# A two-layer hybrid diffusion step: channel-major residual and norm, a reordered low-rank stage, 14 convolution taps on VectorE

### Which function is being tuned?

```
h   = rms_norm(x, norm_w) * (1 + scale) + shift     # shift, scale, gate = silu(cond) @ w_ada + b_ada
A   = attention(low-rank q, low-rank k and v, shared rotary key; latents also read cached keys) * silu(g_a)
B   = b_gate * dwconv3(c_gate * x_conv) * silu(g_b)
C   = multiscale_pool(x_pool) * silu(g_c)
D   = silu(layer_norm(dwconv31(glu))) * silu(g_d)
out = sum_i sigmoid(merge_logits_i) * (branch_i @ w_bproj_i)     # all inputs from one projection h @ w_in
x   = x + gate * (out @ w_out)
y   = rms_norm(x, final_norm_w) after layer 2;  the context's compressed kv and raw key are outputs too
```

### What was edited?

Tensors in DRAM that carry tokens (`x`, `scr`, `cache`, `y`, `kv_o`) are turned on the host or kept with channels on partitions; the norm squares 128x512 tiles, adds them on VectorE and sums over partitions by one product with ones; the output product takes weights as the stationary side; `ga` (the gate of A) moves into the low-rank stage; attention keeps one more score tile in work and a second buffer for group 0; 17 diagonal products and 14 VectorE steps make the convolution; the modulation's turns come later; the final norm of group 1 reads the tiles that are still in SBUF.

```diff
-    xin = [di("x0", [TG[0], D]), di("x1", [TG[1], D])]
-    cache = di("cache", [2, 256, 320])
+    xin = [di("x0", [D, TG[0]]), di("x1", [D, TG[1]])]
+    cache = di("cache", [2, 320, 256])
-    w_out = di("w_out", [2, 4, 128, 16 * 512])
+    w_out = di("w_out", [2, 16, 128, 16 * 128])
-    kv_os = [do("kv_o0", [4, 2, 256, 320]), do("kv_o1", [2, 2, 256, 320])]
+    kv_os = [do("kv_o0", [2, 320, TG[0]]), do("kv_o1", [2, 320, TG[1]])]
...
-        P_v = lambda i, n: vw(SCR + 43 * KB + (i % 4) * 2560, BF16, n)
+        P_v = lambda i, n: vw(SCR + 43 * KB + 512 + (i % 5) * 2560, BF16, n)
...
+        def norm_pieces(nxt, n):
+            if nxt == (0, 1):
+                return (2 * (n - 20), 2 * (n - 20) + 1) if 20 <= n < 28 else ()
+            if nxt == (1, 0):
+                return (2 * n, 2 * n + 1)
+            return (n // 2,) if nxt == (1, 1) and n % 2 == 0 else ()
+        def ga_share(gs, m):
+            f0, f1, fn = ga_parts(gs)
+            steps = 8 * gs.NH
+            return f1 + (fn - f1) * m // steps, f1 + (fn - f1) * (m + 1) // steps
+        def ga_parts(gs):
+            return (4, 8, 16) if gs.GEN else (2, 5, 8)
...
         def pe_program():
+            def ada_turn(la, nb, i):
+                key = ("adat", la, nb)
+                b = claim(key, dve_tile, key)
+                pe.wait_ge(dve_tile, ("ada", la, nb))
+                for j in range(4):
+                    ins = t.matmul(bk(b, j * 2, j * 2 + 2), lhsT=brow_v(i)[:, j * 128:(j + 1) * 128], rhs=ident2, start=True, stop=True)
+                ins.then_inc(*pe_tile.up(key))
+            def square_sum(src, made, key, freed):
+                pe.wait_ge(*made)
+                b = claim(key, act_tile, freed)
+                group(bk(b), [(ones, src)], key)
+            def group_sums(l, g):
+                for th in range(GS[g].NH):
+                    square_sum(os2_v(th), (dve_tile, (l, g, "os2", th)), (l, g, "rsum", th), (l, g, "rsq", th))
             def low_rank(l, g):
                 ...
-                for th in range(gs.NH):
-                    rms_sum(l, g, "q", 4, th)
+                if (l, g) != ORDER[0]:
+                    group_sums(*ORDER[ORDER.index((l, g)) - 1])
+                (ckv and kpe products, which stood behind the q products)
+                ga_units(0, f0)
+                for th in range(gs.NH):
+                    square_sum(sq_v(0) if th == 0 else sq_v(1), (dve_tile, (l, g, "qadd", th)), (l, g, "qsum", th), (l, g, "qrt", th))
+                for th in range(gs.NH):
+                    square_sum(ksq_v(th), (dve_tile, (l, g, "kadd", th)), (l, g, "ksum", th), (l, g, "krt", th))
+                ga_units(f0, f1)
                 ...
+                        ga_units(*ga_share(gs, h * gs.NH + th))
...
             def attention(l, g):
-                for i in range(n_it + 3):
-                    if 0 <= i - 3 < n_it:
-                        values(i - 3)
+                for i in range(n_it + 4):
+                    if i + 2 < n_it:
+                        scores(i + 2)
+                    if 0 <= i - 4 < n_it:
+                        values(i - 4)
                     if 0 <= i - 2 < n_it:
                         turn(i - 2)
-                    if i + 2 < n_it:
-                        scores(i + 2)
...
             def branch_d(l, g):
                 def stage1(c):
                 ...
                     for th in range(gs.NH):
                         proj(l, g, "gd", c, th, "act")
+                    if a:
+                        ada_turn(*a, 8 + c)
                 def stage2(c):
-                        group(hv(bk(b)), [(dg_v(c % 2, k), u[...]) for k in range(24)], key)
+                        group(hv(bk(b)), [(dg_v(c % 2, k), u[...]) for k in range(17)], key)
...
             def output(l, g):
-                        group(bk(b), [(mg_v(g, j, tt * 128, tt * 128 + 128), wslot(wl[j // 4])...) for j in range(16)], key)
-                        ... norm_back(*nxt, did - 1)
+                for j in range(16):
+                    w = wt(("wout", l, g, j))
+                    wv = wslot(w).rearrange("p (k m) -> p k m", k=16)
+                    for th in range(gs.NH):
+                        n = j * gs.NH + th
+                        key = (l, g, "o", n)
+                        b = claim(key, dve_tile, key)
+                        group(bk(b), [(wv[:, k, :], mg_v(g, k, th * 512, th * 512 + 512)) for k in range(16)], key)
+                        if nxt == (0, 1) and n == 18:
+                            square_sum(ns2_v(), (dve_tile, (0, 1, "ns2")), (0, 1, "nsum", 0), (0, 1, "nrt", 0))
...
         def act_program():
+            def norm_apply(l, g, m):
+                k, th = m % 16, m // 16
+                act.wait_ge(dve_tile, (l, g, "nx", m))
+                a.activation(out=hT_v(g, k, th * 512, th * 512 + 512), in_=nx_v(l, g, m), func=AF.Identity,
+                             bias=shift_c(l, g, k), scale=scale_c(l, g, k)).then_inc(*act_tile.up((l, g, "na", m)))
             def attention(l, g):
-                for i in range(n_it + 2):
+                for i in range(n_it + 3):
-                    j = i - 2
+                    j = i - 3
...
         def dve_program():
+            def norm_scale(l, g, m):
+                th = m // 16
+                dve.wait_ge(d_x[m % 16], (l, g, m if l + g else m % 16))
+                xv = nx_v(l, g, m)
+                tt_(xv, xv, rs_v(th * 512, th * 512 + 512), ALU.mult, (l, g, "nx", m))
             def branch_d(l, g):
-                        for k in range(24, 31):
+                        for k in range(17, 31):
             def output(l, g):
-                        tt_(yo_v(n), bk(bank_of[key]), gbc_v(cb * 512, cb * 512 + 512), ALU.mult, key)
-                        tt_(yo_v(n), yo_v(n), xres_v(r), ALU.add, (l, g, "yo", n))
+                    d.scalar_tensor_tensor(out=yo_v(l, g, n), in0=bk(bank_of[key]), scalar=gate_c(l, g, j), in1=xres_v(n), op0=ALU.mult, op1=ALU.add).then_inc(
+                        *dve_tile.up(key))
+                    if n >= 1:
+                        add_square(n - 1)
+                    for m in norm_pieces(nxt, n):
+                        norm_scale(*nxt, m)
...
         def sp_program():
             def output(l, g):
+                for n in range(4):
+                    res_load(n)
+                for m in range(min(ahead, 8)):
+                    norm_load(*nxt, m)
+                ...
+                for n in range(N):
+                    if n + 12 < N:
+                        res_load(n + 12)
+                    ... store of yo_v(l, g, n) to scr, then
+                    for m in norm_pieces(nxt, n):
+                        if done < NX:
+                            norm_load(*nxt, done)
```

More of the change, by code:

```diff
@@ L371, in ada, with ga_units @@
                     ins.then_inc(*pe_tile.up(key + (q,)))
[L372 to L394, removed]
+            def ada_turn(la, nb, i):
[12 more added lines that the diff above has]
+                    square_sum(os2_v(th), (dve_tile, (l, g, "os2", th)), (l, g, "rsum", th), (l, g, "rsq", th))
             def low_rank(l, g):
                 gs = GS[g]
+                f0, f1, fn = ga_parts(gs)
+                def ga_units(m0, m1):
+                    for m in range(m0, m1):
+                        proj(l, g, "ga", m // gs.NH, m % gs.NH, "act")
                 n = 0
@@ L445, in low_rank @@
[L445 to L454, removed]
@@ L574, in stage2 @@
                         b = claim(key, act_tile, (l, g, "lsq", c, th))
-                        group(hv(bk(b)), [(dg_v(c % 2, k), u[:, 2 * th:2 * th + 2, PAD + k - 15:PAD + k - 15 + 256]) for k in range(24)], key)
+                        group(hv(bk(b)), [(dg_v(c % 2, k), u[:, 2 * th:2 * th + 2, PAD + k - 15:PAD + k - 15 + 256]) for k in range(17)], key)
                 stage1(0)
@@ L757, in low_rank, with root, group_roots, ga_units @@
+            def root(out, key_sum, key, nfeat):
+                act.wait_ge(pe_tile, key_sum)
+                a.activation(out=out, in_=bk(bank_of[key_sum]), func=AF.Sqrt, bias=epsT[:], scale=1.0 / nfeat).then_inc(*act_tile.up(key))
+            def group_roots(l, g):
+                for th in range(GS[g].NH):
+                    root(rs_v(th * 512, th * 512 + 512), (l, g, "rsum", th), (l, g, "rsq", th), D)
             def low_rank(l, g):
                 gs = GS[g]
-                if (l, g) != ORDER[0]:
-                    act.wait_ge(dve_tile, (ORDER[ORDER.index((l, g)) - 1]) + ("odone",))
-                    act.wait_ge(pe_tile, (ORDER[ORDER.index((l, g)) - 1]) + ("o", 3, GS[ORDER[ORDER.index((l, g)) - 1][1]].NT - 1))
+                f0, f1, fn = ga_parts(gs)
+                prev = ORDER[ORDER.index((l, g)) - 1] if (l, g) != ORDER[0] else None
+                def ga_units(m0, m1):
+                    for m in range(m0, m1):
+                        c, th = m // gs.NH, m % gs.NH
```

(147 more changed lines are left out.)

822 lines of the change are left out of this document (335 added, 487 removed).

### Where does the old version spend its time?

How to read it: one execution, slowest core, us unless ns; L and a number is a source line. 1 busy time by engine, 2 the same in 40 slices (tenths; PEclk the granted TensorE clock), 3 DMA queues, 4 the chain that set the end, 5 groups by cost and what they waited for, 6 DMA issues and landing times.

```text
span 5948.6 us, 67164 instructions; the slowest of 8 cores (5902.1 to 5948.6 us)
## 1 busy us (share of the span) xinstructions
PE 5327.6 (90%) x24740; PEld 2451.6 (41%) x24740; DVE 2158.8 (36%) x3450; ACT 1592.5 (27%) x2927; POOL 492.9 (8%) x932
## 2 busy tenths in 40 slices
PE   5786898899999997999977868999999998789997
PEld 2333343444444443444443434444444444334443
DVE  0436435334222233442225363554322224354223
ACT  1336433111111123711132464421111112381111
POOL 1000000110000000011100000000000000001110
PEclk7779998999999997999989999999999999799998
DMA  9320354674445485588884202234444348489998
GB/s 183 69 49 1 56 94 71 100 115 80 77 74 83 72 198 88 88 137 157 151 197 86 49 1 40 46 64 70 79 75 84 69 89 204 88 188 147 153 152 191
DMA packets 175295, 597.33 MB, mean 100 GB/s; under 512 B 19760, under 2 KB 26288, under 8 KB 168184
## 3 DMA queue, kind: packets, MB, share of 16 engines
q0 software_dynamic: 133632, 479.26, 48.5%
q1 hardware_dynamic: 41344, 113.78, 6.2%
HBM read 1030.44 MB, written 41.71 MB: 180 GB/s over the span
## 4 chain that ended last, share of the span: by engine, by line
PE 79%; DVE 8%; ACT 4%; DMA 4%; issue 4%; SPq 0%; DVEq 0%; POOL 0%; ACTq 0%; POOLq 0%
PE psum L347 74%; DVE arena L1036 2%; DVE smax L1220 2%; DMA arena<-w_ada 2%; DMA arena<-scr 1%; DVE psum L1289 1%; PE psum L517 1%; ACT arena L877 1%; PE psum L518 1%; PE psum L528 1%; PE psum L369 1%; DVE arena L1247 1%; ACT arena L842 1%; PE psum L387 1%; DMA arena<-x 0%
## 5 line engine op out<-in xcount | busy, mean ns | idle before, releaser
L347 PE MATMUL psum<-arena 128*128 128x512 bf16 x21360 | 4734.4, 385 | 128.5 <-DVE arena L1036 32.8
L347 PEld LDWEIGHTS psum<-arena 128*128 128x128 bf16 x21360 | 2108.5, 99 | 2730.3 <-issue 339.3
L1036 DVE TENSOR_TENSOR arena<-psum,arena 128x512 f32<-128x512 f32 (+3 forms) x700 | 475.0, 679 | 2532.3 <-PE psum L347 2307.1
L716 ACT ACTIVATE arena<-psum 128x512 f32<-128x512 f32 (+2 forms) x794 | 462.8, 591 | 2457.0 <-PE psum L347 2424.1
L1036 DVE TENSOR_TENSOR arena<-arena 128x512 f32<-128x512 f32 (+10 forms) x862 | 592.9, 706 | 124.8 <-ACT arena L918 26.8
L705 POOL DMA_DIRECT2D arena<-w_in x600 | 317.6, 530 | 3005.5 <-PE psum L347 2562.0
L1289 DVE SCALAR_TENSOR_TENSOR psum<-arena,pv,psum 128x512 f32<-128x512 f32 x336 | 253.5, 755 | 236.1 <-PE psum L347 201.0
L517 PE MATMUL psum<-arena 128*128 128x512 bf16 (+1 forms) x448 | 172.0, 384 | 152.6 <-ACT arena L842 150.6
L1220 DVE TENSOR_REDUCE smax<-psum 128x1 f32<-128x1280 f32 (+1 forms) x192 | 216.2, 1128 | 181.5 <-PE psum L518 153.8
L842 ACT ACTIVATE arena<-psum,smax 128x1280 bf16<-128x1280 f32 (+1 forms) x192 | 200.1, 1042 | 148.8 <-DVE smax L1220 125.9
L877 ACT ACTIVATE arena<-identb,pv 128x128 bf16<-128x128 bf16 x768 | 227.3, 388 | 0.0
(11 more groups left out here) (96 smaller groups left out, 1512.5 us busy)
## 6 DMA issues: line engine op xcount, KB each, us to landing
arena<-w_in POOLq DMA_DIRECT2D x600, 512.0 KB, 7.1
arena<-w_bproj POOLq DMA_DIRECT2D x128, 512.0 KB, 6.9
arena<-w_ada POOLq DMA_DIRECT2D x96, 512.0 KB, 8.6
arena<-w_out POOLq DMA_DIRECT2D x64, 512.0 KB, 8.6
scr<-arena SPq DMA_DIRECT2D x96, 256.0 KB, 10.0
arena<-scr SPq DMA_DIRECT2D x24, 1024.0 KB, 15.1
arena<-x SPq DMA_DIRECT2D x12, 1024.0 KB, 12.4
arena<-x SPq DMA_DIRECT2D x48, 256.0 KB, 14.8
```

The lines of the kernel that those rows point to most:

```text
L347: ins = t.matmul(out, lhsT=a, rhs=b, start=(i == 0), stop=(i == len(pairs) - 1))
L716: a.activation(out=out, in_=bk(bank_of[key], 0, n, parts), func=func, scale=scale).then_inc(*act_tile.up(done or key))
L1036: d.tensor_tensor(out=out, in0=x, in1=y, op=op).then_inc(*dve_tile.up(key))
```

### How long did it take before?

| | |
|---|---|
| median of 3 runs | 5935.2 us (5923.74 to 6050.31) |
| profiled execution | 5949.68 us, span of its slowest core 5948.6 us |
| PE busy | 5327.6 us, 90% of the span |
| DVE, ACT, POOL busy | 2158.8, 1592.5, 492.9 us |
| chain that ended last | PE 79%, DVE 8%, ACT 4%, DMA 4%, issue 4% |
| first projection of (0,0) starts | 185.89 us |
| last output product ends | about 5907 us |
| HBM | 1030.44 MB read, 41.71 MB written |

### Did it help?

The kernel now needs 3.6% less time.

The changed kernel is faster: the ratio to the kernel before is 0.9636 (95% interval 0.9574 to 0.9698), some 216 us of 5930.84. The median of its four runs, 5833.76 us, lies above its comparable ones, 5698.28 and 5726.9 us, because two were taken while half of the chip ran at a lower granted clock; the ratio leaves these out. The prediction was 5580 us, 5470 to 5710.

What follows compares the result with a forecast made beforehand. TensorE was taken as the bound, busy 90% of the span with 79% of the chain of waits. Taps 50, norm transposes 40, start and end 45, modulation 40, low rank 90, attention 90: 355 us, so 5580 us, range 5470 to 5710.

Steps and rivals of the forecast that it cites:

- low rank: Low-rank stages: gate products between the norms fill TensorE's idle time, cache transposes and some fp32 sums go; 90 us over four.
- the boundaries: Stages holding the norm's transposes: 68 us busy and 87 us idle go, but DMA share is already high; 40 us counted.
- the start and the end: Start and end of the kernel: x no longer follows the modulation; 45 us gained.
- the taps: Convolution: seven of 24 tap products move from TensorE to VectorE, saving 74 us; VectorE's steps mostly fit; net 50 us.
- The end: Convolution's last block: its taps have no product behind them, so 24 us of the 74 us saved come back.
- Attention: Attention of 1024 tokens, no engine busy over 169 of 250 us: added depth and second buffer give 45 us a layer, 90.
- The modulation's turns: Modulation: its turns wait 65 us for VectorE; moved behind projections, they give 40 us.

### Why was the prediction wrong?

The direction was right; the time was forecast 5580 us and came out near 5715 by the ratio (0.9636 of 5930.84), outside 5470 to 5710. The gain is 216 us, not 355.

**The main cause of the gain** is work and waits taken from TensorE between a merge and the next attention. On one core of each kernel (5924.2 and 5689.6 us), the stretches from the start or a branch C to the next attention fell by 180 us together, and 141 of these lie in the four low-rank stages. Of the 180, 74 us belong to the gate products placed between the norms: with these put last again, and all else as changed, the median core took 5767 us instead of 5693, and the difference lay in just these stretches. It is fewer waits and a higher granted clock: in the first low-rank stage 0.98 instead of 0.92 with the gate last. The other 106 us are the earlier start (20), the stretches up to the last output evictions (19), and 67 us of low rank from the turns of cache and keys that are gone, fewer fp32 sums, the new order and the clock; what is in these 67 was not taken apart by runs.

The prediction had 175 us for this: 90 for low rank, 40 for the boundaries where the norm's turns went, 45 for the start and the end. Measured are 195: 141, 19, and 20 with 15. The sum came near because the parts missed both ways: low rank was undersized, and the boundaries gave half. There the prediction had itself named the limit, a DMA share of 0.89 to 0.91: the output stretch of (0,0) took 139.8 us against 139, though its turns were gone, at a share of 0.88, and over the whole execution VectorE's output steps waited 71.2 us for the stores of earlier ones.

**The step that failed is the taps.** The prediction said that the 7 more VectorE steps mostly fit beside TensorE, with 74 us of products saved, 24 us paid at the ends, net 50 us won. They cost some 40: with the steps put back to 7 the kernel took 5661 to 5664 us where it took 5698 and 5727, the cores' median fell by 42 us, and branch D of (0,0), (0,1), (1,0) fell by 7, 12 and 16 us. In the kernel before, 14 steps alone lengthened branch D by 115 us and the kernel from 5932.54 to 6061.7. Three sizes in the sum were wrong:

- A step was counted at its duration, 755 ns. Each step adds to the bank that the step before wrote, and waits for it: 14 take 12.09 us from start to start, 0.86 us each. 28 steps are 24.2 us, not 21.1. With 5.2 us of sums, gating and handover a block costs VectorE 29.4 us, not 26, more than the 28.7 us that the prediction gave TensorE. VectorE became the limit, and in (1,0) a block shortened only from 31.1 to 29.4 us.
- The end was counted as one block's extra steps, 24 us over four stages. But VectorE, with no slack, is still at its last block when TensorE comes to the layer norm's sums: TensorE waits 25.3 us there in (1,0), and 30.7 in (0,0), where with 7 steps it waits 2.5 us in either. Two stages alone pay 51 us.
- Nothing was counted for what stands in VectorE's own order beside the steps. In branch D of (1,1) the final norm of group 0 runs on VectorE, as it did before; but the change cut it into 32 small pieces, whose loads wait for stores. Left out, with 14 steps kept, the stage fell from 200 to 162 us. With 7 steps and the final norm kept it stayed at 188 to 199 us, against 163 before. So the new form of the final norm keeps this stage long, with 14 steps or 7. (Beside the old form, in the kernel before, the 14 steps cost the stage 30 us.) The prediction did not see this.

**Attention: a buffer misread.** The prediction gave 90 us to one more score tile in work and a second buffer. Measured are 50 us in the two long stages (267.8 and 256.5 us to 237.1 and 236.8). The change doubles the buffer for the last two key tiles only; ScalarE's copy of the first eight still waits for the values product, 54.7 us a stage. A full second buffer took that wait away and gave 14 us more a stage, 223 us; other waits then took its place. The granted clock rose along with it, on that core from 0.87 and 0.91 in the two stages to 0.95 and 0.96, and to 0.98 and 0.99 with the full buffer; how much of the gain is the clock's was not taken apart.

**The modulation's turns** were given 40 us and gave some 59: branch B of (0,0) fell by 24 us, and branch D of (0,0) by 35 at equal steps (353.6 to 318.8 us). TensorE had waited 24.7 and 27.6 us for the turns in these two branches, and waits for none there now; no run moved the turns alone. The move also shielded the kernel from the steps: with the turns left at their old place, the 14 steps made TensorE wait 81.7 us for them in branch D of (0,0), and not 27.6.

In sum, on that one core: 180 + 15 + 53 + 59 us won, 45 lost to the steps (branch D, 985.6 against 940.4 us with 7; another core has 33) and 28 to the final norm (branch D of (1,1) with 7 steps, 190.3 against 162.7 before), which gives 234, against 235 between the two spans. Against the forecast of 355 the steps are 95 us short, attention 37 and the final norm 28; the turns and the stretches between merge and attention gave 19 and 20 more.

### What carries over to other kernels?

- Before work goes from a busy engine to one that seems idle, add up that engine's period in the stage from start to start, with the waits inside a dependent chain, and compare it with the period of the other; a busy share of 36% over the span said nothing about a stage where the sum was 29.4 against 28.7 us.
- When the helper has no slack left, the price is paid at the next point where the busy engine needs the end of its chain, and by everything that queues behind it in its own order.
- Independent products placed between the links of a norm were worth 74 us with no work removed; and a "second buffer" counts only where the tile that is waited for really has two.

### What did the runs show of the hardware?

- A chain of dependent VectorE steps into one PSUM bank (128x512 fp32) starts a step every 0.86 us, where one lasts 0.755 us; eight adds in which pairs are independent of each other took 5.49 us, 0.69 each. The Trainium skill (VectorE: DVE Perf Modes, The DRAIN you can't avoid) says that a semaphore behind every VectorE instruction costs nothing extra, on a run of copies. The eight adds here do not agree with that: the second of a pair, which has no wait, starts 0.61 us after the first, and an add behind a wait 0.79 us after the one before. In the chain of steps the rows show 0.1 us from the end of a step to the start of the next; no run took its wait away, so how much of it the semaphore is stays open.
- The outputs of (0,0) and (0,1) moved 215 and 229 GB/s at a DMA share of 0.88 and 0.97. That of (0,0) took 139.8 us against 139 before, although TensorE had 70 matmuls less in it; that of (0,1) took 110 us from its first product to its last eviction, against 112 before, although 128 of the norm's turns were gone from it.
- The granted clock fell where TensorE waited. In the first low-rank stage of one core it was 0.90 in the kernel before, where TensorE waited 36 us for other engines, 0.92 with the gate products put last (24 us) and 0.98 with them between the norms (5 us).
